# Four output-projection units started inside the last chunk's output chain, and the group-norm weight multiplied ahead of the deviation

**Profile.** The page is one execution under the profiler, slowest core; times in us unless marked ns, Lnnn a source line. Parts: engine busy times, 40 slices in busy tenths (PEclk is TensorE's granted clock), DMA queues, the critical chain, the costliest instruction groups (busy, mean ns, idle before and its releaser), DMA issues.

```text
span 712.0 us, 23001 instructions; the slowest of 8 cores (703.1 to 712.0 us)
## 1 busy us (share of the span) xinstructions
PE 652.6 (92%) x9050; PEld 562.6 (79%) x9050; DVE 498.6 (70%) x814; ACT 402.9 (57%) x758; POOL 161.2 (23%) x187
## 2 busy tenths in 40 slices
PE   3999999999999989888888999999999858899998
PEld 3778867677888777777768999999999845688886
DVE  4586868667575757573346898886677882889996
ACT  5576545453543544330535687775555764788874
POOL 0220004254333122332121332210002711022100
PEclk9999999999999999999967999999999976999999
DMA  8723211111122111221273577677775971789991
GB/s 239 246 82 96 60 32 45 64 64 34 34 64 75 49 63 35 61 63 63 61 233 100 161 270 243 228 217 255 229 239 184 309 257 58 238 285 317 348 340 40
DMA packets 32521, 108.23 MB, mean 152 GB/s; under 512 B 3456, under 2 KB 5760, under 8 KB 32416
## 3 DMA queue, kind: packets, MB, share of 16 engines
q1 hardware_dynamic: 32352, 106.68, 46.4%
q0 software_dynamic: 64, 0.10, 0.0%
HBM read 106.14 MB, written 0.52 MB: 150 GB/s over the span
## 4 chain that ended last, share of the span: by engine, by line
PE 77%; DVE 10%; issue 6%; ACT 3%; DMA 2%; DVEq 0%; POOL 0%; ACTq 0%; SPq 0%; POOLq 0%
PE ps L432 15%; PE ps L2043 13%; PE ps L672 7%; PE ps L434 6%; PE ps L470 6%; PE ps L977 5%; PE ps L669 5%; PE ps L1040 2%; DMA w_raw<-weights 2%; DVE w_lo L405 2%; PE ps L448 2%; PE ps L1013 1%; PE ps L839 1%; PE ps L1033 1%; PE ps L1018 1%
## 5 line engine op out<-in xcount | busy, mean ns | idle before, releaser
L405 DVE TENSOR_TENSOR w_lo<-w_raw,w_hi 128x1024 fp32r<-128x1024 f32 x172 | 215.6, 1265 | 55.2 <-ACT w_hi L400 51.7
L400 ACT CAST w_hi<-w_raw 128x1024 fp32r<-128x1024 f32 x172 | 180.2, 1050 | 64.3 <-PE ps L434 21.8
L432 PE MATMUL ps<-h,w_hi 128*128 128x384 f32 (+1 forms) x296 | 83.8, 361 | 0.0
L434 PE MATMUL ps<-h,w_lo 128*128 128x192 f32 (+1 forms) x296 | 72.9, 246 | 0.0
L432 PE MATMUL ps<-hidden,w_hi 128*128 128x384 f32 x256 | 72.9, 359 | 0.0
L434 PE MATMUL ps<-hidden,w_lo 128*128 128x192 f32 x256 | 64.1, 250 | 0.0
L672 PE MATMUL ps<-own_x,w_own 128*128 128x196 f32 x272 | 60.7, 349 | 3.4 <-issue 3.1
L470 PE MATMUL ps<-h_first_half,w_hi 128*128 128x512 f32 x144 | 48.1, 417 | 12.0 <-DVE h_first_half L510 10.9
L434 PEld LDWEIGHTS ps<-h,w_lo 128*128 128x128 f32 x296 | 57.7, 195 | 0.0
L432 PEld LDWEIGHTS ps<-h,w_hi 128*128 128x128 f32 x296 | 56.7, 192 | 0.1
L672 PEld LDWEIGHTS ps<-own_x,w_own 128*128 128x128 f32 x272 | 43.7, 191 | 8.1 <-issue 5.7
(11 more groups left out here) (305 smaller groups left out, 1393.5 us busy)
## 6 DMA issues: line engine op xcount, KB each, us to landing
w_raw<-weights SPq DMA_DIRECT2D x172, 512.0 KB, 4.9
w_own<-weights SPq DMA_DIRECT2D x17, 512.0 KB, 3.5
x_first_half<-xw SPq DMA_DIRECT2D x4, 512.0 KB, 9.2
x_second_half<-xw SPq DMA_DIRECT2D x4, 512.0 KB, 13.0
own_x<-xw SPq DMA_DIRECT2D x2, 392.0 KB, 4.8
residual<-xw SPq DMA_DIRECT2D x1, 768.0 KB, 9.4
constants<-consts SPq DMA_DIRECT2D x1, 672.0 KB, 12.7
lora_w<-lora SPq DMA_DIRECT2D x1, 512.0 KB, 10.4
```

Source lines behind the costliest of these rows:

```text
L400: nc.scalar.copy(WH[slot][:, :], WR[raw][:, :]).then_inc(w_hi, 1)
L405: nc.vector.tensor_tensor(WL[slot][:, :], WR[raw][:, :], WH[slot][:, :].bitcast(F32), ALU.subtract).then_inc(w_lo, 1)
L432: nc.tensor.matmul(pair, WH[slot][:, w], both(k), start=first and k == 0, stop=False, skip_group_check=True)
L434: m = nc.tensor.matmul(acc_hi(a, n), WL[slot][:, w], both(k)[:, 0], start=False, stop=last and k == KD - 1, skip_group_check=True)
```

**Old kernel.**

| what | value |
|---|---|
| median of 3 runs | 713.97 us (713.75 to 714.82) |
| the profiled execution | 713.5 us |
| its span, slowest core (core 2) | 712.0 us; the cores 703.1 to 712.0 us |
| core 6, the next slowest | 711.8 us |
| TensorE busy in the span | 652.6 us (92%) |
| last body of core 2, about | 355 to 379 us |
| granted clock of core 2, 362 to 363 / 363 to 364 | 0.77 / 0.50 |
| 370 to 380 / 382 to 383 / 383 to 384 | 0.50 / 0.50 / 0.99 |
| TensorE busy on core 2, 378.8 to 398 us | 19.20 of 19.20 us |

**Reference program.**

```python
    mu = jnp.mean(out, axis=-1, keepdims=True)
    var = jnp.mean(jnp.square(out - mu), axis=-1, keepdims=True)
    out = (out - mu) * lax.rsqrt(var + LNX_EPS)
    out = out * lnx_w.reshape(RWKV_HEADS, RWKV_HEAD) + lnx_b.reshape(RWKV_HEADS, RWKV_HEAD)
    out = out + jnp.sum(r_h * k_h * r_k, axis=-1, keepdims=True) * v_h
    y_b = (out.reshape(bsz, s, RWKV_WIDTH) * g).astype(h.dtype)
    return jnp.concatenate([y_a, y_b], axis=-1) @ w_out
...
        x = x + y
        x = x + squared_relu_mlp(rms_norm(x, norm_mlp[layer]), mlp_up[layer], mlp_down[layer])
```

**Patch.** TensorE does blocks 0 to 3 of unit 2 after the four transposes of the deviations and those of unit 3 after the four gate products; the later loops follow. GpSimd's product with the group-norm weight moves from behind VectorE's product with the inverse deviations to ahead of it: it waits for ScalarE's squares, and VectorE's product waits for it. This second part holds for both chunks that have an output chain.

```diff
                     m = TR(bank(B_OUT)[:, p], SQO[:, p], ident)
                 out_pe.done(m, c, "vt")
+                if c == NT - 1:
+                    mixed_pe(t, 2, range(4))
...
                 out_pe.done(m, c, "gate")
+                if c == NT - 1:
+                    mixed_pe(t, 3, range(4))
...
                 out_pe.wait(dve, c, "vt")
+                out_pool.wait(dve, c, "m2")
                 out_dve.done(TT(k_part(c), k_part(c), bank(B_OUT), ALU.mult), c, "m1")
...
             if outp:
-                out_pool.wait(dve, c, "m2")
+                out_dve.wait(dve, c, "m1")
                 prep_pool.wait(dve, c, "lb")
...
+            if outp:
+                out_act.wait(pool, c, "sq")
+                out_pool.done(TT(k_part(c), k_part(c), vb(V_LW), ALU.mult), c, "m2")
             dense_pool(pool, n, range(7, 11))
-            if outp:
-                out_dve.wait(pool, c, "m1")
-                out_pool.done(TT(k_part(c), k_part(c), vb(V_LW), ALU.mult), c, "m2")
...
-            for i in two:
+            for i in range(4):
                 mixed_pe(t, i, range(4, KD))
-            residual_pe(t, "out", lambda k: M2[:, k], L, range(2, KD))
+            residual_pe(t, "out", lambda k: M2[:, k], L, range(4, KD))
```

**Effect.** New time over old: 1.0063, so slower.

The changed kernel takes 719.51 us (716.01 to 740.46, 8 runs) beside 713.81 us for the kernel before in the same comparison. The ratio is 1.0063, with a 95% interval of 1.0039 to 1.0088: slower, outside the range that was forecast. The ratio leaves out the executions in which a lowered granted clock stretched the cores of a die; the medians do not. In the profiled execution the spans of the eight cores run from 704.7 to 716.4 us; their mean is 711.6 us, where it was 707.4 us.

What follows compares the result with a forecast made beforehand. It took the output chain and residual stage as one serial path, with VectorE setting the pace from unit 0. A net gain of 0 to 1.5 us was likeliest; it predicted 713.0 us, range 711.2 to 715.0, without a full sum.

Steps and rivals of the forecast that it cites:

- a gain of 1.4 to 1.6 us set against a half clock of 1.9 us: Unit 0 ends 1.4 to 1.6 us earlier; half clock after the longer wait for h gives back most of it.
- the wait of about 2.6 us: TensorE reaches the up-projection sooner, so its 0.94 us wait for h becomes about 2.6 us.
- the earlier end of unit 0: Output chain: without gaps the clock is back before the gate, and unit 0 ends 1.4 to 1.6 us earlier.
- the 2.3 us that core 6 was to gain: Core 6, where TensorE resumed at half clock after the gap, gains about 2.3 us by unit 2.
- 0.7 was reckoned: Last transpose to end of unit 0, at full clock: the chain goes from about 6.0 us to 5.3 us.
- VectorE's pace as given: From unit 0 on VectorE sets the pace, one block of h per 2.95 us at the end.
- worst case: The strongest way to a slower time, giving 715.5 us; slower by over 0.2% had chance 0.13.
- A half clock that stays through the tail (+1.4 us): With half clock throughout, the output chain grows by 1.4 us, as unit 2 (2.1 us) holds up the gate.
- its other way: The clock drops in the longer wait on the slowest core: -1.4 + 1.9 us, and a little more.

**Why the prediction was wrong.**

The measured time was 719.5 us, where 713.0 us, in a range of 711.2 to 715.0, was predicted.

**The main cause.** The change lets TensorE finish the output projection earlier, while VectorE, which takes the units out of PSUM and makes the blocks of h, does not get faster. TensorE therefore waits 2.4 us for block 5 of h (the sixth of eight), its clock falls to half, and the MLP's first units run in part at 1.2 GHz on every core. The stretch from block 5 of h to the MLP's fourth unit grew from 5.70 to 8.20 us. With twelve products that compute nothing put into that wait the clock stayed full, the stretch was 5.70 us again, and the kernel took 715.3 us instead of 719.5. With the kernel before left as it was, but for 24 products of TensorE taken out ahead of the same wait, the time rose to 717.5 us from 714.0. The block products alone, without the moved GpSimd product, took 718.4 us. This agrees with the Trainium skill, "TensorE: Matmul & The Clock Gate", Part 1, which says that how busy TensorE has been of late sets its clock; the granted clock of 0.50 behind or within waits of 2.4 us bears it out. Its section "Loop structure matters more than you think" warns of a wait between matmuls, there for a DMA, here for VectorE.

**The step that failed: a gain of 1.4 to 1.6 us set against a half clock of 1.9 us.** The prediction had the wait of about 2.6 us (measured 2.43 to 2.44) and the half clock behind it, so the mechanism was named. But it let the earlier end of unit 0 carry through to the MLP, which it did not, and it took the half clock to last about 4 us, to cost 1.9 us, and to be only somewhat likelier than not. Measured were 6.8 us on seven cores of eight and 3.4 us on one, and a mean cost of 2.5 us. Even by the prediction's own terms the half clock outweighs the gain of unit 0; a net gain was left only with the 2.3 us that core 6 was to gain. A stretch at half clock is to be sized by the rows of the same kernel: before the change its stretches in the output chain were 3.4, 6.8 and 20.5 us long.

**A second price was not in the sum at all.** At the start of the QKV stage, which makes queries, keys and values behind the MLP, six cores were at half clock for 6.8 us, where before none was for more than 3.4 us; 0.94 us more is spent there (22.55 us against 21.61). With the earlier wait filled the stage took 21.57 us. That the half clock at the MLP's start brings this price is not shown: with the 24 products taken out, six cores lost the clock at the MLP's start, and the QKV stage took 21.7 us.

**The gain in the chain was right, but did not reach h.** The prediction had unit 0 end 1.4 to 1.6 us earlier, with the clock back before the gate. From the variance products to VectorE's first addition of unit 0 the mean gain over eight cores was 1.40 us (11.00 to 9.60); on the cores whose clock was full until just before that addition, 0.64 us (9.73 to 9.09), where 0.7 was reckoned. The rest goes with less half clock in that stretch: before, all eight cores had some of it, after the change two. Three things took the gain away before block 5 of h was made:

- 0.35 us where VectorE takes off the mean, found in the kernels with the moved weight product and not in those without it. The reason is open.
- 0.55 us in the residual stage, where VectorE takes the units out of PSUM. The prediction took VectorE's pace as given and moved the whole stage earlier. But the pace depends on what GpSimd does beside it. VectorE's addition of a unit's copied half (a 128x192 tensor-tensor) took 0.35 us, or 0.75 us where GpSimd's addition of squares was already running, and VectorE then needs 2.95 us per unit and not some 2.55. Before the change 3 to 5 of the first six such additions were short ones (4.1 in the mean), after it 2 on every core. That is some 0.85 us, of which 0.3 us came back elsewhere in the stage. The step "core 6 gains about 2.3 us by unit 2" falls with it.
- 0.9 us more ahead of the variance products, most likely by the chance of one execution: after the change six cores had half clock there, before it three. The kernel with 24 products fewer, whose chain is that of before, had five and took 6.40 us there, where before and after took 5.87 and 7.12.

On the cores whose clock was full up to unit 0, the way from the first output product of the last chunk's second half to block 5 of h took 32.8 us after and 32.7 us before. There was no gain for the half clock to give back.

**The forecast of the slow side was too small.** Its worst case was 715.5 us. A half clock that stays through the tail (+1.4 us) gives that; its other way, a loss of 1.9 us against a gain of 1.4, adds up to 714.5 us only. With the gain at nothing, the loss at 2.5 us and the 0.9 us of the QKV stage, the same reckoning gives 713.8 + 3.4 = 717.2 us. The remaining 2.3 us are not all explained: 0.4 us lie ahead of the last chunk's second half and 0.4 us behind the QKV stage, and the slowest of eight cores moves more than the mean (5.0 us against 3.5 us, in the means over the compared executions).

**What to carry to other kernels.**

Work moved into the gaps of one engine only helps if the engine that it next waits for gets done earlier too. Otherwise the gap moves downstream, and if it is TensorE's, small gaps may add up to one that is followed by half clock; here that cost 2.5 us, more than the closed gaps gave. Ask of each gap closed where it will open again, and what runs behind it. As a test, fill the new wait with products that nobody reads, or take work away ahead of it: if the time falls with more work, or rises with less, the clock is the first suspect, and the granted clock behind the wait tells.

**What the runs showed of the hardware.**

- Waits of 2.43 to 2.44 us were followed, or cut into, by half clock on 8 of 8 cores of the changed kernel and on 6 of 8 of the kernel with 24 products less. All these 14 cores had two smaller waits just ahead, one of 0.45 to 1.35 us and one of 0.21 to 0.24. Four cores waited as long and kept full clock: two of the kernel with 24 products less, whose one such wait was 0.22 or 0.25 us, and two of the kernel with the weight product alone moved, which had none. A single wait of up to 1.74 us, as in the kernel before, cost no core its clock. But with the block products alone added, in an execution with a granted clock of 0.81, a wait of 2.38 us with none over 0.10 us just ahead cost all eight cores the clock. So a wait of 2.4 us may or may not cost the clock, and one execution does not tell.
- The fall can come after the wait is over: 1.5 us after TensorE had gone on, on one core, and 0.8 us ahead of its end on another (at 397.8, the wait ending at 398.6).
- VectorE's addition of 128x192 that reads a copied half took 0.35 us or about 0.75 us. In the six traces other than that of the block products alone there are 384 of them. In each of the 239 long ones GpSimd's addition of squares was already running and ended 0.53 to 0.57 us after VectorE's had begun; in none of the 145 short ones was that so: GpSimd was idle there, or began at the same time or later. GpSimd's own addition took 0.60 us at its shortest and 1.23 us at its longest. That the two hold one another up is the likely reading; no kernel without GpSimd's addition was run. The timeline of core 5 of the changed kernel, units 1 and 2:

```profile
382.28 0.35 DVE L1587 TENSOR_TENSOR residual<-residual,hi_lo_part 128x192 f32<-128x192 f32 x1
...
384.15 1.23 POOL L1534 TENSOR_TENSOR squares<-squares 128x192 f32<-128x192 f32 x1 [13.94 <-ACT squares L1519]
...
384.84 0.75 DVE L1587 TENSOR_TENSOR residual<-residual,hi_lo_part 128x192 f32<-128x192 f32 x1
```

- VectorE's product that takes off the mean began 0.11 us after the end of TensorE's mean product on every core of the kernels without the moved weight product, and 0.46 us after it on every core of those with it, at full clock and at half. The reason is open.
